# Input blocks of a layer's first projections by seven block products instead of eight, with the convolution and the row scans re-ordered around them

## The diff under test

The four z blocks and the six xbc blocks use the seven-product scheme too, with forms of the activations in unused tiles of `proj` and partial results in `work`. GpSimd makes four sums of weights for each block. ScalarE keeps the first partial result and writes the first corner; VectorE makes the four other combinations, and they are interleaved with the gate rows' operations and with the convolution's. The prompt part of the convolution stays tile by tile, with an input buffer per block in place of one per tile; the sample part (32 of the 544 tokens) is done once for all twelve tiles, and its bias is added there. Silu of z is applied in place for three of the four quarters.

```diff
-FAST = {x: n for n, x in enumerate(QKV_BLOCKS)}
+IN_BLOCKS = [("z", 0), ("z", 1)] + [("xbc", i) for i in range(6)] + [("z", 2), ("z", 3)]
+FAST_BLOCKS = IN_BLOCKS + QKV_BLOCKS
+FAST = {x: n for n, x in enumerate(FAST_BLOCKS)}
...
-        cin = cpad[:, 1536:1536 + 2 * NT].rearrange("p (b t) -> p b t", b=2)
+        cins = [cpad[:, 1536:1536 + 2 * NT].rearrange("p (b t) -> p b t", b=2), proj[:, 30:32, :]]
+        taps = cpad[:, 1536:1536 + 384].rearrange("p (i j t) -> p i j t", i=12, j=NSEQ)
...
-        F5, F6, F7, F3 = [work[:, a:a + 1088].rearrange("p (q t) -> p q t", q=4) for a in (0, 2564, 3652, 6656)]
+        in_forms = [proj[:, t:t + 2, :].rearrange("p a t -> p (a t)").rearrange("p (q t) -> p q t", q=4) for t in (20, 22, 24, 26)]
+        qkv_forms = [work[:, a:a + 1088].rearrange("p (q t) -> p q t", q=4) for a in (0, 2564, 3652, 6656)]
...
+        in_parts = [work[:, a:a + HALF] for a in (1600, 5252, 5632)]
+        qkv_parts = G[:, 3, 0:HALF], G[:, 3, HALF:NT], G[:, 5, 0:HALF]
...
+            def sum_weights(name, i):
+
+                b, n = AT[name, i], FAST[name, i]
+                pool.wait_ge(w_loaded[b % RING], 16 * (b // RING))
+                if n:
+                    pool.wait_ge(group_done, product(*FAST_BLOCKS[n - 1], 5))
+                add(XT1, quarter(b, 0, 0), quarter(b, 0, 1))
+                pool.wait_ge(weight_sums, WSUMS * n + 1)
+                add(XT2, XT1, quarter(b, 1, 1))
+                add(quarter(b, 0, 1), quarter(b, 0, 1), quarter(b, 1, 1))
+                pool.wait_ge(weight_sums, WSUMS * n + 2)
+                if n:
+                    pool.wait_ge(group_done, product(*FAST_BLOCKS[n - 1], 6))
+                add(XT4, XT2, quarter(b, 1, 0))
+
+            for n, (name, i) in enumerate(IN_BLOCKS):
+                sum_weights(name, i)
+                if n == 5:
+                    pool.wait_ge(m_ready, 1)
+                    store(mm_p, G[64:68, 4, 511:512])
+                    store(mm_s, G[64:68, 4, 512:NT])
...
+            def fast_emptied(n):
+
+                pe.wait_ge(c11_out, n)
+                pe.wait_ge(sums_out, SUMS * n)
+
...
                 b, n = AT[name, i], FAST[name, i]
+                F5, F6, F7, F3 = forms_of(name)
                 wait_block(b)
                 if n:
                     pe.wait_ge(c11_out, n)
-                else:
+                if (name, i) in (IN_BLOCKS[0], QKV_BLOCKS[0]):
                     for s in acc_free:
                         pe.wait_ge(s, ACCS[name, i] // 2 + 1)
-                    pe.wait_ge(forms_ready, 4)
+                    pe.wait_ge(forms_ready, 8 if name == "qkvo" else 4)
...
-                dense_block("z", i, uT)
+                fast_block("z", i, uT)
             for i in range(4):
-                dense_block("xbc", i, uT)
+                fast_block("xbc", i, uT)
...
             ssd_in(0)
+            fast_emptied(len(IN_BLOCKS))
...
-            def fast_copies(name, i):
+            def fast_keep(name, i):
 
                 n = FAST[name, i]
                 act.wait_ge(group_done, product(name, i, 1))
                 if n:
                     act.wait_ge(sums_out, SUMS * (n - 1) + 2)
-                nc.scalar.copy(kept1, PS[:, 0, 0:HALF]).then_inc(p1_kept, 1)
+                nc.scalar.copy(parts_of(name)[0], PS[:, 0, 0:HALF]).then_inc(p1_kept, 1)
+
+            def fast_c11(name, i):
+
                 act.wait_ge(group_done, product(name, i, 3))
-                nc.scalar.copy(out_quarter(i, 0, 0), PS[:, 0, 0:HALF]).then_inc(c11_out, 1)
+                nc.scalar.activation(out_quarter(name, i, 0, 0), PS[:, 0, 0:HALF], ACT.Silu if name == "z" else ACT.Copy
+                                     ).then_inc(c11_out, 1)
...
+            fast_keep("z", 0)
             act.wait_ge(row_dve, 1)
             do(nc.scalar.activation(G[0:68, 1, :], G[0:68, 1, :], ACT.Exp, scale=-1.0), rexp_ready)
             act.wait_ge(row_dve, 2)
...
+            def z_rest(i):
+
+                n = FAST["z", i]
+                act.wait_ge(sums_out, SUMS * n + 4)
+                t = out_quarter("z", i, 1, 0)
+                nc.scalar.activation(t, t, ACT.Silu).then_inc(z_silu, 1)
+                act.wait_ge(sums_out, SUMS * n + 5)
+                t = out_tile("z", i, 1)
+                nc.scalar.activation(t, t, ACT.Silu).then_inc(z_silu, 1)
...
-            def conv_in(i):
-                act.wait_ge(group_done, done("xbc", i // 2, i % 2))
-                nc.scalar.copy(halves(cin[:, i % 2, :]), acc(i % 2)).then_inc(conv_x, 1)
-                act.wait_ge(conv_x, i + 1)
-                act.sem_inc(acc_free[i % 2], 1)
-
-            def conv_out(i):
-                act.wait_ge(conv_pre, i + 1)
-                do(nc.scalar.activation(proj[:, i, :], proj[:, i, :], ACT.Silu, bias=vv("conv_b", i)), conv_silu)
-
...
+            fast_c11("z", 0)
+            z_rest(0)
+            fast_keep("z", 1)
+            fast_c11("z", 1)
+            z_rest(1)
+            fast_keep("xbc", 0)
             row_exponentials()
-            for i in range(2, 8):
-                conv_out(i - 2)
-                conv_in(i)
-            act.wait_ge(tok_psum, 1)
-            for bank, w, a0 in ((6, 64, 0), (7, 16, 64)):
-                do(nc.scalar.copy(tg[:, 0:4, a0:a0 + w], PS[:, bank, 0:4 * w].rearrange("p (c n) -> p c n", c=4)))
-                do(nc.scalar.copy(tg[0:32, 4, a0:a0 + w], PS[0:32, bank, 4 * w:5 * w]), tok_ready)
-            do(nc.scalar.copy(exl[:], PS[:, 6, 320:512].rearrange("p (h s) -> p h s", h=16)))
-            do(nc.scalar.copy(wpb[:], PS[:, 7, 80:128].rearrange("p (h s) -> p h s", h=4)), tok_ready)
-            for i in range(8, 12):
-                conv_out(i - 2)
-                conv_in(i)
-            conv_out(10)
-            conv_out(11)
+            fast_c11("xbc", 0)
+            for i in range(1, 6):
+                if i == 4:
+                    act.wait_ge(tok_psum, 1)
+                    for bank, w, a0 in ((6, 64, 0), (7, 16, 64)):
+                        do(nc.scalar.copy(tg[:, 0:4, a0:a0 + w], PS[:, bank, 0:4 * w].rearrange("p (c n) -> p c n", c=4)))
+                        do(nc.scalar.copy(tg[0:32, 4, a0:a0 + w], PS[0:32, bank, 4 * w:5 * w]), tok_ready)
+                    do(nc.scalar.copy(exl[:], PS[:, 6, 320:512].rearrange("p (h s) -> p h s", h=16)))
+                    do(nc.scalar.copy(wpb[:], PS[:, 7, 80:128].rearrange("p (h s) -> p h s", h=4)), tok_ready)
+                fast_keep("xbc", i)
+                conv_out(2 * i - 2)
+                fast_c11("xbc", i)
+                conv_out(2 * i - 1)
             act.wait_ge(rep_psum, 1)
             do(nc.scalar.copy(tg[:, 4, :], PS[:, 6, 0:80]), tok_ready)
-            z_tiles(4, 8)
+            fast_keep("z", 2)
+            conv_out(10)
+            fast_c11("z", 2)
+            conv_out(11)
+            z_rest(2)
+            fast_keep("z", 3)
+            act.wait_ge(conv_pre, 13)
+            o = proj[:, 0:12, TP:NT]
+            do(nc.scalar.activation(o, o, ACT.Silu), conv_silu)
+            fast_c11("z", 3)
+            z_rest(3)
...
+            def make_forms(x, forms):
+
+                F5, F6, F7, F3 = forms
+                do(v.tensor_tensor(F5, corner(x, 0, 1), corner(x, 1, 1), ALU.subtract), forms_ready)
+                do(v.tensor_tensor(F6, corner(x, 0, 0), F5, ALU.subtract), forms_ready)
+                do(v.tensor_tensor(F7, corner(x, 0, 1), corner(x, 0, 0), ALU.subtract), forms_ready)
+                do(v.tensor_tensor(F3, corner(x, 1, 0), F6, ALU.subtract), forms_ready)
+
+            def fast_second(name, i):
+
+                n = FAST[name, i]
+                kept1, part2, _ = parts_of(name)
+                dve.wait_ge(group_done, product(name, i, 2))
+                dve.wait_ge(p1_kept, n + 1)
+                do(v.tensor_tensor(part2, PS[:, 1, 0:HALF], kept1, ALU.subtract), sums_out)
+
+            def fast_third(name, i):
+
+                kept1, _, part3 = parts_of(name)
+                dve.wait_ge(group_done, product(name, i, 4))
+                do(v.tensor_tensor(part3, PS[:, 1, 0:HALF], kept1, ALU.subtract), sums_out)
+                dve.wait_ge(group_done, product(name, i, 5))
+                do(v.tensor_tensor(out_quarter(name, i, 1, 1), PS[:, 2, 0:HALF], part3, ALU.add), sums_out)
+
+            def fast_c21(name, i):
+
+                dve.wait_ge(group_done, product(name, i, 6))
+                do(v.tensor_tensor(out_quarter(name, i, 1, 0), PS[:, 3, 0:HALF], parts_of(name)[2], ALU.subtract), sums_out)
+
+            def fast_c12(name, i):
+
+                dve.wait_ge(group_done, product(name, i, 7))
+                do(v.tensor_tensor(out_quarter(name, i, 0, 1), PS[:, 2, 0:HALF], parts_of(name)[1], ALU.add), sums_out)
+
+            def fast_last(name, i):
+                fast_c21(name, i)
+                fast_c12(name, i)
+
+            make_forms(uT, in_forms)
...
+            fast_second("z", 0)
```

(188 more changed lines are left out.)

## The computation

```python
def causal_conv(u, buf, w, b):
    t = u.shape[1]
    z = jnp.concatenate([buf.astype(u.dtype), u], axis=1)
    y = sum(z[:, k:k + t] * w[k] for k in range(SSD_CONV)) + b      # SSD_CONV = 4
    return jax.nn.silu(y), z[:, -(SSD_CONV - 1):]

def token_mixers(u, states, pool_valid, lw):
    ...
    z, xbc, dt, q, k, v, ig, fg, og, up, gl = jnp.split(u @ lw['w_in'], _IN_OFFSETS, axis=-1)
    xbc, conv_new = causal_conv(xbc, conv_s, lw['conv_w'], lw['conv_b'])
    xs, bm, cm = jnp.split(xbc, ...)
    ...  # ssd_scan over xs, bm, cm; the result is multiplied by silu(z)
```

## Where the time went without the edit

| | |
|---|---|
| time, median of 3 | 1373.17 us (1372.69 to 1375.08) |
| the profiled execution's own time | 1375.78 us, span 1374.0 us |
| TensorE busy | 1299.5 us, 95% of the span |
| VectorE, ScalarE, GpSimd busy | 551.3, 242.4 and 207.0 us |
| chain of waits that ended last | TensorE 84%, DMA 7%, VectorE 6% |
| mean granted TensorE clock | 0.986 |

### Profiler output for the unedited kernel

The page is one execution under the profiler, slowest core; times in us unless marked ns, Lnnn a source line. Parts: engine busy times, 40 slices in busy tenths (PEclk is TensorE's granted clock), DMA queues, the critical chain, the costliest instruction groups (busy, mean ns, idle before and its releaser), DMA issues.

```text
span 1374.0 us, 15122 instructions
## 1 busy us (share of the span) xinstructions
PE 1299.5 (95%) x6068; PEld 950.7 (69%) x6068; DVE 551.3 (40%) x1068; ACT 242.4 (18%) x362; POOL 207.0 (15%) x246
## 2 busy tenths in 40 slices
PE   5999999999999999999999999999989998999954
PEld 2688888877877788888888777777658744444421
DVE  0628424554448132225446443431345372111117
ACT  1122211121111010012222222210001111111114
POOL 0000004980002233410000001110000010000020
PEclk9999999999999999999999999999999999999987
DMA  9711331221523212222122345556571644999843
GB/s 386 273 65 62 94 97 55 89 93 47 201 93 153 92 62 92 98 97 85 43 84 72 125 154 184 158 178 247 232 294 47 216 158 159 355 345 363 324 147 117
DMA packets 46611, 214.24 MB, mean 156 GB/s; under 512 B 5456, under 2 KB 19120, under 8 KB 32328
## 3 DMA queue, kind: packets, MB, share of 16 engines
q1 hardware_dynamic: 32720, 158.18, 31.8%
q0 software_dynamic: 13824, 55.13, 11.7%
HBM read 181.60 MB, written 32.05 MB: 155 GB/s over the span
## 4 chain that ended last, share of the span: by engine, by line
PE 84%; DMA 7%; DVE 6%; ACT 2%; issue 1%; SPq 0%; DVEq 0%; POOL 0%; ACTq 0%; POOLq 0%
PE PS L683 43%; PE PS L698 11%; PE PS L1223 6%; PE PS L1124 4%; PE PS L1241 3%; DMA ring<-in_wstream 3%; DMA proj<-in_wexp 3%; PE PS L1071 1%; PE PS L739 1%; PE PS L825 1%; PE PS L1011 1%; PE PS L856 1%; DMA ring<-in_wexp 1%; PE PS L1001 1%; PE PS L774 1%
## 5 line engine op out<-in xcount | busy, mean ns | idle before, releaser
L683 PE MATMUL PS<-uT,ring 128*128 128x272 f32 x1920 | 455.6, 395 | 0.2 <-ACTq L1349 0.2
L683 PEld LDWEIGHTS PS<-uT,ring 128*128 128x128 f32 x1920 | 360.4, 190 | 85.1 <-issue 14.4
L683 PE MATMUL PS<-proj,ring 128*128 128x272 f32 x768 | 181.2, 393 | 2.5 <-ACT proj L1396 1.6
L683 PEld LDWEIGHTS PS<-proj,ring 128*128 128x128 f32 x768 | 144.6, 190 | 34.8 <-issue 2.8
L1223 PE MATMUL PS<-proj,work 128*128 128x512 f32 x160 | 71.4, 599 | 4.0 <-DMA proj<-in_wexp 4.0
L1124 PE MATMUL PS<-ring,merged 128*128 128x256 f32 x256 | 58.3, 386 | 0.0
L1223 PEld LDWEIGHTS PS<-proj,work 128*128 128x128 f32 x160 | 29.9, 192 | 39.1 <-issue 37.9
L1124 PEld LDWEIGHTS PS<-ring,merged 128*128 128x128 f32 x256 | 48.7, 193 | 8.1 <-issue 1.6
L2196 DVE TENSOR_TENSOR work<-work,PS 128x256 f32<-128x256 f32 x16 | 6.7, 421 | 110.3 <-ACT work L1554 109.3
L698 PE MATMUL PS<-uT,ring 128*128 128x272 f32 x192 | 48.0, 393 | 1.1 <-DVEq L1717 1.1
L698 PE MATMUL PS<-work 128*128 128x272 f32 x192 | 47.9, 392 | 0.0
(11 more groups left out here) (459 smaller groups left out, 1560.0 us busy)
## 6 DMA issues: line engine op xcount, KB each, us to landing
ring<-in_wstream SPq DMA_DIRECT2D x79, 1024.0 KB, 5.0
proj<-in_wexp SPq DMA_DIRECT2D x10, 3072.0 KB, 13.7
ring<-in_wexp SPq DMA_DIRECT2D x6, 3072.0 KB, 11.9
expert_rows<-proj SPq DMA_DIRECT2D x16, 512.0 KB, 12.7
proj<-in_caug POOLq DMA_DIRECT2D x10, 514.0 KB, 5.9
out_cm_s<-proj POOLq DMA_DIRECT2D x10, 514.0 KB, 5.0
proj<-in_wstream SPq DMA_DIRECT2D x4, 1024.0 KB, 9.3
expert_rows<-proj POOLq DMA_DIRECT2D x1, 4096.0 KB, 14.2
```

The costliest lines, as they stand in the source:

```text
L683: last = mm(acc(mi)[:, h, :], wblk(b % RING, kt, mi), rhs[:, kt, h * HALF:(h + 1) * HALF], start=kt == 0, stop=kt == KT - 1)
```

## Measured

The kernel now needs 0.76% less time.

| | before | after |
|---|---|---|
| median of 6 | 1374.99 us | 1364.18 us (1360.73 to 1367.66) |
| ratio, 95% interval | | 0.9924 [0.9905, 0.9943] |
| profiled execution, its span | 1375.78 us, 1374.0 us | 1367.15 us, 1365.1 us |
| TensorE busy | 1299.5 us | 1286.4 us |
| VectorE, GpSimd busy | 551.3, 207.0 us | 585.5, 261.9 us |

The change is 10.8 us faster, where 15.7 us were forecast (1373.2 - 1357.5), and the time lies 1.2 us above the range of 1354 to 1363 us.

What follows compares the result with a forecast made beforehand. TensorE was taken to bound the kernel where the change acts (84% of the chain of waits). 1373.2 - 19.2 (ten blocks) + 3.5 (1.5 at the start, 2 within blocks) = 1357.5 us, range 1354 to 1363 us.

Steps and rivals of the forecast that it cites:

- Seven products in place of eight give back 1.92 us per block: In the ten z and xbc blocks: 14.76 us per dense block against 12.84 us, 19.2 us less in all.
- The forms of the activations cost 1.29 to 2.24 us each: Ahead of z 0: four forms, 5.2 to 9.0 us, end at 49.9 to 53.6 us; TensorE wait taken as 1.5 us.
- What the pause costs: TensorE's wait ahead of z 0: between nothing and 3.6 us, entered as 1.5 us, with no clock loss mentioned.
- VectorE's combinations of the seven results come in time by half a microsecond or so: Within the z and xbc blocks: VectorE empties PSUM between products in time; 2 us taken for all these waits.
- The tightest place: Within the blocks: around the gate rows' exponentials, which stand ahead of a PSUM copy on ScalarE; margin about half a microsecond.
- The sum: Whole kernel: 1373.2 us less 19.2 us gain plus 3.5 us of waits gives 1357.5 us.
- The strongest way to the other side: Each block: GpSimd's sums stretch VectorE, two deadlines missed, TensorE waits over 2 us; about 1376 us; no chance of its own.

## Afterwards

### Why the prediction was wrong

The changed kernel took 1364.18 us against 1374.99 us, 10.8 us less; forecast were 1357.5 us, 15.7 us less than 1373.2 us. **The main cause of the shortfall is that GpSimd's sums of weights and VectorE's work hold each other up.** With these sums left out, and everything else in place, the end of the last z block came 18.3 us earlier than before the change (181.25 against 199.57 us); with them it came only 7.9 us earlier (191.63 us), and 9.8 and 8.9 us in two more traces.

- *Seven products in place of eight give back 1.92 us per block, 19.2 us in ten blocks, and all of it lies on TensorE's path.* Right. Without GpSimd's sums 18.3 us of it showed at the end of the stage. In the first pair of traces the stage's gain was also kept to the end: 7.9 us there, 8.9 us in the span (1374.0 to 1365.1 us).
- *The forms of the activations cost 1.29 to 2.24 us each; TensorE waits between nothing and 3.6 us, "I take 1.5 us".* This is the step that failed most. The pause came near the upper end, and z 0 began 3.2 us later (53.26 against 50.06 us). The trace of the kernel before held the answer: its forms of q, k, v and o that took 2.24 us ran beside sums of weights, the one that took 1.29 us had begun ahead of them, and the change puts sums beside the new forms as well. Only the first escaped: 1.29, then 2.92, 2.23 and 2.23 us. With GpSimd held back until the forms were done, all four took 1.29 us.
- *What the pause costs.* It was reckoned as its own length. TensorE's clock fell to about one half behind it, and two products that take 3.67 us took 6.77 us, 3.1 us more; in a second trace 1.8 us more. A pause put into the kernel before, with dense blocks and GpSimd idle, did the same: it delayed z 0 by 3.0 us and the end of the stage by 4.8 us, and the time rose by 4.2 us (ratio 1.0031 [1.0020, 1.0042]). So the start cost 6.3 us in the first trace, and 5.0 and 5.3 us in two more, not 1.5 us.
- *VectorE's combinations of the seven results come in time by half a microsecond or so; "I take 2 us for all these waits".* They cost 4.2 us, in xbc 0, xbc 1 and z 3. The mechanism was named (GpSimd's sums may stretch VectorE's passes), its size was halved. The tightest place was not the exponentials of the gate rows but the running maxima of z 1: two scans and two 4 x 1 additions took 4.4 us beside the sums and 1.2 us without them. Without the sums a wait of 0.3 us was left of all three.
- *The sum.* 19.2 - 3.5 = 15.7 us became 19.2 - 6.3 - 4.2 = 8.7 us, 7.9 us in the trace; TensorE's short restarts behind each pause (0.1 us each) are part of the rest. The measured times gained 2.8 to 3.6 us more than these stages: 10.8 us in the first timing, 12.6 and 12.5 us in two later ones (1360.02 and 1362.60 us), against 7.9, 9.8 and 8.9 us in their traces. Where that comes from is not shown. What follows the last z block, which the change hardly touches, took between 1167.7 and 1174.4 us in the eight traces of all kernels, so a few microseconds of one execution say little. That the first time lay outside the range and the two later ones inside it is within this scatter; the missing 3 to 5 us of gain are in all three.
- *The strongest way to the other side, over 2 us lost in each block,* did not come: the blocks from xbc 2 to z 2 ran without a pause. GpSimd's sums ran there mostly beside the combinations, which took 0.44 us all the same, and VectorE's convolution passes mostly at other times.

The page "SBUF — State Buffer" of the Trainium skill states (section "Who interferes with whom") that a VectorE instruction with two inputs in SBUF contends with a GpSimd instruction that reads SBUF, and that whichever issues second blocks until the other is through; one with at most one SBUF input, outside certain copy and scalar modes, does not. The traces agree: the forms and the 4 x 1 addition (0.15 against 1.04 us) waited, the combinations that read one operand from PSUM took 0.44 us with the sums and without. In one place they do not agree: the second form began 0.48 us before the first sum, and yet the form took 2.92 us and the sum its usual 1.28 us, so which of the two is held up does not follow from these starts.

An estimate from rows of the kernel before, with 1.29 us for the first form and 2.24 us for each of the other three, puts the end of the forms at 44.66 + 8.0 = 52.7 us, 2.6 us behind the old start of z 0 and not 1.5 us; 3.2 us came.

What was repaired by one wait shows the worth of the start: with GpSimd's sums held until the forms were made, z 0 began at 49.98 us, the clock stayed at 1.00, and the stage was 3.5 us shorter in two pairs of traces although the second product then waited 0.9 us for its weights. The time fell by 2.9 us (medians of ten, 1359.6 against 1362.4 us). That the later pauses are worth their 4.2 us in the time as well was not timed by itself.

### What to carry to other kernels

When work is handed to an idle engine, look in the trace for the same operation of its neighbour once with and once without that engine busy (here 1.29 and 2.24 us for equal shapes), and take the price that belongs to the new overlap. A pause of TensorE is not always worth its length: look at the granted clock behind it, and put work that must precede a stage of products where the helper engine is still free. A saving on the critical engine is read from the stage with the suspected helper taken out (18.3 us here), and the difference to the real one is what the helper costs.

### What the runs showed of the hardware that was not expected

- A VectorE addition on 4 partitions x 1 element took 1.04 us beside a sum of weights on GpSimd (1.26 us) and 0.15 us without: the length of the wait is set by the other engine's instruction, not by its own. The hold-up works both ways: the sums took 2.2 to 2.3 us beside the forms and about 1.26 us alone. A VectorE instruction with a single input can be held up too: a copy of 128x35 took 1.00 us beside a sum and 0.18 us without.
- Waits of 2.7 to 3.6 us (three traces of the changed kernel) and 2.2 us (pause put into the kernel before) ahead of the z blocks brought the granted clock to about one half for some 3 to 6 us of work, for a loss of 1.8 to 3.1 us. A wait of 2.3 us shortly before, ahead of the gate rows' products at 40.4 us, left it at 1.00 in the same traces, and so did the waits of 0.8 to 1.2 us later. Length alone does not tell; why the fall lasts longer in one execution than in another stays open.
